# Loads reordered, a layer's weights spread, v and output tiles alternated, conversions brought forward, in an eight-core encoder step

### What does this kernel compute?

```python
for i in range(4):
    h = rmsnorm(x, norm_g[i])
    if i in (0, 3):      # p = h @ pool_in_w, width 2E
        y = einsum(windowed_means(u) - u, w_grp) * scale
    elif i == 1:         # a, gl, z = split(h @ conv_in_w), width 3E
        y = silu(layernorm(depthwise_conv31(a * sigmoid(gl)) + b))
    else:                # u, v, z = split(h @ sgu_in_w), width 3E
        y = u * (tril(w_s) @ layernorm(v) + b_s)     # in chunks of 128 rows
    x = x + (y * silu(z)) @ out_w
return rmsnorm(x, final_g), states
```

### What was edited?

Five edits, of which the diff shows the core:

- In group 0 the sync engine issues the loads of group 1's first rows at step 0, ahead of the remaining f32 weights, and the last rows of group 1 ahead of the first out-weight loads, which now wait for step 15.
- A new layer's in-weight chunks are allowed one more a step from its first group's step 0 on, in every layer; and in the convolution `put` and `get` are issued ahead of the weight loads of the step.
- In the gating groups but the first, output tiles stand between v tiles on all engines. `vtile` is the body of the old `vrows` loop for one tile, `vstat` and `vaggr` are the two halves of the old `vstats`.
- In convolution groups 1 to 10 seven chunks are converted a group in place of four, so that all 116 are done with that layer.
- In the last gating group the tables for the states are loaded at step 11 in place of 5.

```diff
+V_OUT = ((1, 0, (0,)), (1, 1, ()), (1, 2, (1,)), (1, 3, (2, 3)),
+         (2, 0, (4,)), (2, 1, (5,)), (2, 2, (6,)), (2, 3, (7,)))
...
             else:
                 vrows(n, 0, 0)
-            vrows(n, 1, 1)
-            row_sum(n - 2)
-            out(n - 1, 0, 2, n)
-            out(n - 1, 1, 3, n)
...
-                out(n - 1, m, 3 + m, n)
-                if m == 4 and g == 0:
...
+                row_sum(n - 2)
+                for c, q, ms in V_OUT:
+                    vtile(n, c, q, 1 if c == 1 else 4)
+                    for m in ms:
+                        out(n - 1, m, 2 + m + (m > 1), n)
...
             vrows(n, 0)
-            vrows(n, 1)
+            if n == 2 * NG:
+                vrows(n, 1)
             row_rs(n - 2)
             row_sq(n - 1, 0)
             row_sq(n - 1, 1)
-            vrows(n, 2)
+            vrows(n, 2 if n == 2 * NG else 1)
             for m in range(2, 8):
+                if m == 7 and n > 2 * NG:
+                    vrows(n, 2)
                 row_sq(n - 1, m)
...
             vstats(n, 0)
-            vstats(n, 1)
-            out(n - 1, 0)
-            out(n - 1, 1)
-            vstats(n, 2)
             if g == 0:
+                vstats(n, 1)
+                out(n - 1, 0)
+                out(n - 1, 1)
+                vstats(n, 2)
                 w.wait_ge(d_sgu, "all")
                 for hd in range(4):
...
                         vec_sb.sem, vec_sb.add("wm"))
-            for m in range(2, 8):
+            else:
+                for c, q, ms in V_OUT:
+                    vstat(n, c, q)
+                    if q == 3:
+                        vaggr(n, c)
+                    for m in ms:
+                        out(n - 1, m)
+            for m in range(2, 8) if g == 0 else ():
                 out(n - 1, m)
-                if g == 0 and m == 4:
...
-                if st % 4 == 0:
+                if g == 0 and st % 4 == 0:
                     stage(6 + 4 * (n - 1) + st // 4 + 1)
+                if g and st % 2 == 0:
+                    stage(50 + 7 * (g - 1) + st // 2 + (st < 14))
...
-            if g == GL:
-                order = order[:(8, 16, 6)[nl - 1]]
-            elif nl == 1:
-                order = order[:10 + 2 * pos]
+            order = order[:(8, 16, 6)[nl - 1] + (0 if g == GL else max(pos, 0))]
...
-            for j in {4: (0, 1, 2), 5: (3, 4), 6: (5, 6), 7: (7, 8), 8: (9, 10), 12: (11,), 13: (12, 13), 14: (14, 15)}.get(s, ()):
+            for j in {5: (3, 4), 6: (5, 6), 7: (7, 8), 8: (9, 10), 12: (11,), 13: (12, 13), 14: (14, 15)}.get(s, ()):
                 xn_load(1, j)
...
             for s in range(16):
                 if n == 0:
+                    if s == 0:
+                        for j in range(3):
+                            xn_load(1, j)
                     for i in {0: (9, 10, 11, 12), 2: (13,), 4: (14, 15, 16), 5: (17,), 6: (18,), 8: (19,)}.get(s, ()):
                         first_load(i)
-                if n or s >= 14:
+                if n:
                     step(n, s)
                 if n and s >= 2 and s % 2 == 0:
...
                     first_rows(s)
+                    if s == 15:
+                        step(n, s)
...
         def conv(n):
             g = n % NG
             for st in range(16):
-                step(n, st)
                 if g == GL and st < 15:
                     stc_load(n, st + 1)
                 put(n, st)
                 if st >= 1:
                     get(n, st - 1)
+                step(n, st)
...
-                if g == GL and pos == 5:
+                if g == GL and pos == 11:
                     w.wait_ge(mm_tile, (n, "v", 11))
```

More of the change, by code:

```diff
@@ L518, in conv, with vtile, shift @@
             ln_sum(n)
+        def vtile(n, c, q, pos):
+            key = (n, "v", 4 * c + q)
+            take(key)
+            for sl in (2 * q, 2 * q + 1):
+                w.wait_ge(d_win[sl], (2, sl))
+            for k in range(8):
+                w.wait_ge(vec_sb, (n, "h", k))
+                inst = e.matmul(bank(key, 512), lhsT=h[:, n % 2, k, 128 * c:128 * c + 128],
+                                rhs=win[:, 2 * q:2 * q + 2, k * 256:(k + 1) * 256], start=(k == 0), stop=(k == 7))
+            inst.then_inc(mm_tile.sem, mm_tile.add(key))
+            for sl in (2 * q, 2 * q + 1):
+                win_used[2, sl] = (key, (n, pos))
         def vrows(n, c, pos):
             for q in range(4):
[L522 to L532, removed]
+                vtile(n, c, q, pos)
+        def shift(n):
+            key = (n, "b", 0)
+            take(key)
+            w.wait_ge(vec_sb, "wm")
+            for hd in range(4):
+                inst = e.matmul(bank(key, 128, hd * 128), lhsT=ones_e[:, :], rhs=wm[:, hd, :],
+                                start=True, stop=True)
+            inst.then_inc(mm_tile.sem, mm_tile.add(key))
         def gating(n):
@@ L543, in gating @@
                         vrows(n, 0, 0)
+                vrows(n, 1, 1)
+                row_sum(n - 2)
+                out(n - 1, 0, 2, n)
+                out(n - 1, 1, 3, n)
+                vrows(n, 2, 4)
+                for m in range(2, 8):
+                    out(n - 1, m, 3 + m, n)
+                    if m == 4:
+                        shift(n)
             else:
                 vrows(n, 0, 0)
-            vrows(n, 1, 1)
-            row_sum(n - 2)
-            out(n - 1, 0, 2, n)
-            out(n - 1, 1, 3, n)
-            vrows(n, 2, 4)
-            for m in range(2, 8):
-                out(n - 1, m, 3 + m, n)
-                if m == 4 and g == 0:
[L554 to L560, removed]
+                row_sum(n - 2)
+                for c, q, ms in V_OUT:
+                    vtile(n, c, q, 1 if c == 1 else 4)
+                    for m in ms:
+                        out(n - 1, m, 2 + m + (m > 1), n)
             for ct in range(16):
@@ L1161, in conv, with vstat, vaggr @@
                     hrow(n + 1, 7)
+        def vstat(n, c, q):
+            if n > 2 * NG and q == 0:
+                w.wait_ge(act_sb, (n - 1, "vnb", c))
+            key = (n, "v", 4 * c + q)
+            w.wait_ge(mm_tile, key)
+            if c == 0 and q == 0:
+                w.wait_ge(vec_sb, "bst")
+            elif q == 0:
+                w.wait_ge(vec_sb, (n, "vvar", c - 1))
+            e.bn_stats(out=bst[:, q * 6:(q + 1) * 6], in_=bank(key, 512)).then_inc(
+                vec_sb.sem, vec_sb.add((n, "vst", c)))
         def vstats(n, c):
-            if n > 2 * NG:
-                w.wait_ge(act_sb, (n - 1, "vnb", c))
             for q in range(4):
[L1167 to L1174, removed]
+                vstat(n, c, q)
+            vaggr(n, c)
+        def vaggr(n, c):
             w.wait_ge(vec_sb, (n, "vst", c))
@@ L1181, in states @@
         def states(n, c, q):
-            w.wait_ge(d_tab[0], q)
+            w.wait_ge(d_tab[0], 3)
             w.wait_ge(act_ps, (n, "v", 4 * c + 3))
```

### Where does the old version spend its time?

One profiled execution on the slowest core, in us unless ns is written; L12 is line 12 of the kernel. 1 busy time (PEld: TensorE's weight loads), 2 busy tenths in 40 slices (PEclk: granted clock), 3 DMA queues, 4 the chain that ended last, 5 costly groups with the idle time before them and its releaser, 6 DMA issues.

```text
span 3918.3 us, 80778 instructions; the slowest of 8 cores (3874.6 to 3918.3 us)
## 1 busy us (share of the span) xinstructions
PE 3698.3 (94%) x26574; PEld 2127.7 (54%) x26574; DVE 2366.9 (60%) x3835; ACT 1539.8 (39%) x3536; POOL 976.1 (25%) x1032
## 2 busy tenths in 40 slices
PE   6799999969999999999977999999999899999997
PEld 2455555635555555555534555555555455555554
DVE  4567666635667776666654644445555556676765
ACT  4344444423444444444344222222223234434342
POOL 0333333224444444444321111211000001111111
PEclk8899999989999999999988999999999999999998
DMA  8788888898877777878786555554333644444444
GB/s 258 153 201 201 193 200 192 202 256 198 182 176 170 171 167 175 188 176 189 173 188 186 137 123 132 137 145 127 102 100 96 183 165 136 135 158 128 160 136 167
DMA packets 440904, 652.35 MB, mean 166 GB/s; under 512 B 50992, under 2 KB 379056, under 8 KB 437936
## 3 DMA queue, kind: packets, MB, share of 16 engines
q1 hardware_dynamic: 373680, 586.34, 52.0%
q0 software_dynamic: 66816, 60.85, 13.1%
HBM read 609.63 MB, written 159.00 MB: 196 GB/s over the span
## 4 chain that ended last, share of the span: by engine, by line
PE 77%; DMA 10%; DVE 4%; issue 3%; SPq 2%; POOL 2%; ACT 2%; DVEq 0%; ACTq 0%; POOLq 0%
PE ps L393 45%; PE ps L407 18%; PE ps L528 6%; PE ps L482 5%; DMA asc<-uni 2%; DMA xw<-xr 2%; DMA xn<-xT 2%; DMA xr<-xw 2%; DMA uni<-stconv 1%; PE ps L375 1%; SPq L1635 1%; DVE big L1010 1%; PE ps L422 1%; PE ps L569 1%; POOL accl L1321 1%
## 5 line engine op out<-in xcount | busy, mean ns | idle before, releaser
L393 PE MATMUL ps<-h,win 128*128 128x384 bf16 x12672 | 2173.5, 328 | 58.7 <-DVE h L937 23.2
L393 PEld LDWEIGHTS ps<-h,win 128*128 128x128 bf16 x12672 | 1227.0, 98 | 911.1 <-issue 140.4
L1332 POOL TENSOR_TENSOR accn<-accn,sq 128x384 f32<-128x384 f32 x308 | 307.7, 999 | 2149.7 <-ACT sq L639 1281.3
L407 PE MATMUL ps<-ymA,wr 128*128 128x384 bf16 x4224 | 723.9, 327 | 6.9 <-DMA wr<-wq 6.9
L407 PEld LDWEIGHTS ps<-ymA,wr 128*128 128x128 bf16 x4224 | 410.2, 98 | 299.1 <-issue 33.9
L1363 POOL TENSOR_TENSOR uni<-par 128x1024 bf16<-128x1024 f32 x176 | 353.0, 2008 | 514.2 <-PE ps L482 514.2
L1010 DVE TENSOR_TENSOR_SCAN big<-big 128x399 f32<-128x399 f32 (+1 forms) x264 | 312.3, 1183 | 158.4 <-ACT hp L696 139.7
L639 ACT ACTIVATE sq<-xr 128x384 f32<-128x384 f32 x231 | 120.4, 522 | 605.3 <-DVE xr L953 597.3
L482 PE MATMUL ps<-uni 128*32 128x384 bf16 (+1 forms) x5632 | 276.7, 338 | 52.6 <-DMA uni<-asc 40.3
L953 DVE TENSOR_TENSOR xr<-ps,xr 128x384 f32<-128x384 f32 x264 | 146.2, 554 | 290.4 <-PE ps L407 201.1
L1058 DVE TENSOR_TENSOR accl<-accl,big 128x384 f32<-128x384 f32 x154 | 206.2, 1339 | 143.6 <-ACT big L739 135.8
(11 more groups left out here) (136 smaller groups left out, 3076.7 us busy)
## 6 DMA issues: line engine op xcount, KB each, us to landing
wr<-wq SPq DMA_DIRECT2D x376, 512.0 KB, 5.4
uni<-asc SPq DMA_DIRECT2D x640, 97.8 KB, 3.9
wq<-wst POOLq DMA_DIRECT2D x464, 128.0 KB, 7.1
xw<-xr SPq DMA_DIRECT2D x264, 192.0 KB, 5.6
xn<-xw SPq DMA_DIRECT2D x264, 192.0 KB, 4.2
xr<-xw SPq DMA_DIRECT2D x264, 192.0 KB, 4.5
xn<-xT SPq DMA_DIRECT2D x160, 192.0 KB, 5.3
win<-wq SPq DMA_DIRECT2D x60, 512.0 KB, 8.7
```

Source lines behind the costliest of these rows:

```text
L393: inst = e.matmul(bank(key, T), lhsT=win[:, sl, k * 256 + (ct % 2) * 128:k * 256 + (ct % 2) * 128 + 128], rhs=h[:, n % 2, k, :], start=(k ...
L407: inst = e.matmul(bank(key, T), lhsT=wr[:, s, k * 128:(k + 1) * 128], rhs=ym[:, k, :], start=(k == 0), stop=(k == 15))
L1332: e.tensor_tensor(out=accn[:, :], in0=accn[:, :], in1=sq[:, q % 2, :], op=ALU.add).then_inc(gps_sb.sem, gps_sb.add(("fsqd", q)))
```

### What were the times without the change?

| | |
|---|---|
| median of 3 runs | 3917.82 us (3913.44 to 4530.26) |
| profiled execution, its own time | 3919.88 us |
| its span, slowest core (core 7) | 3918.3 us |
| spans of the 8 cores | 3874.6 to 3918.3 us |
| PE busy | 3698.3 us, 94% |
| VectorE, ScalarE, GpSimd busy | 60%, 39%, 25% |
| mean granted TensorE clock, core 7 | 0.978 |
| queue of the sync engine, share of 16 DMA engines | 52.0% |

### Did it help?

The kernel needs nearly the same time, 0.43% less.

The changed kernel is slightly faster: ratio 0.9957 of the time before, 95% interval 0.9937 to 0.9978, which is about 17 us. The forecast was 38 us less. The profiled execution took 3900.18 us; its cores span 3863.7 to 3898.6 us, against 3874.6 to 3918.3 us before.

What follows compares the result with a forecast made beforehand. The prediction took TensorE to bound the kernel nearly everywhere, leaving only idle time at layer edges to win: 19 + 25 + 2 - 8 = 38 us off 3917.8, so 3880 us, range 3848 to 3922 us.

Steps and rivals of the forecast that it cites:

- The start: Layer 0, group 1: out-weight loads moved behind the last rows win back 15 us of TensorE's wait, plus 4 us for the clock.
- The entry of the convolution: First convolution group: one in-weight chunk a step, behind the shifted rows, wins 22 us, plus 3 us for the clock.
- The conversions in the convolution: Ten convolution groups: three more conversions each lift the DMA share from 0.76 to some 0.88; 8 us lost.
- The prediction's rival: Convolution's ten groups become DMA bound, TensorE loses 10 us a group beyond the gains: about 3970 us; no separate chance given.
- freed DMA time put at nothing: Gating layer: DMA time freed there was counted as worth nothing.
- 2 us for letting v and output tiles alternate: Gating layer: alternating v and output tiles acts in groups where TensorE is already full; 2 us gained.

### Why was the prediction wrong?

The forecast was 38 us less, 3880 us. Measured were 17 us less (ratio 0.9957, interval 0.9937 to 0.9978). The direction was right, the size was less than half.

**Main cause of the outcome.** The first convolution group is held by the load on the DMA engines, so the new order of loads brought 3 us there where 25 us were forecast; and the conversions cost about as much in the convolution as the gating layer gained by losing them. From slowest core to slowest core the span fell by 19.7 us: 14 us in the first layer, 14 us in gating groups 1 to 9 (798.6 to 785.1 us), because no conversions run there any more, 6 us in gating group 10 and 6 us in the three groups at the edges of the convolution, less 19 us in convolution groups 1 to 9 and 1 us in the last layer. Of the first layer's 14 us, 8 are in its group 1 (7.4 us on the median core); the other 6 lie within what its cores differ by. On the median core the conversions cost 15 us in convolution groups 1 to 9 (997.6 us before, 1012.5 us after). With four conversions a group put back, those groups fell to 999.5 us, 14 to 17 us below the kernels timed beside it, while gating groups 1 to 9 spread again from 785.1 to 791.8 us by core and the gating layer's first group took 144.3 us against 137 us. With the old order of v and output tiles put back instead, gating groups 1 to 9 took 778.0 us on all cores. So it is the absence of conversions that evened out the gating layer. The net of moving them is within what the comparison of whole kernels can tell: ratio 0.9971 with four a group, 0.9957 with seven.

**The start, forecast 19 us, measured 7 us in group 1 of the first layer.** The mechanism was right: the last rows of group 1 stood in the sync engine's order behind out-weight loads that wait for conversions. With those loads alone put back ahead of the rows, group 1 took 87.1 us again, against 80.1 us in the changed kernel. The size was wrong. I took 15 us of a 23.2 us wait of TensorE for the rows as removable, and 4 us for the clock on top. The granted clock did rise, from 0.70 to 0.83 in 120 to 160 us on the slowest cores, but the wait for the rows only fell to 15.2 us, and group 1 at 80.1 us is still 15 us above the 64.7 us of the next one.

**The entry of the convolution, forecast 25 us, measured 3 us (119.7 to 117.0 us).** This is the step that failed, and the largest error. The prediction quoted a DMA share of 0.94 to 0.99 and then charged the idle time to the order of the loads: two 512 KB chunks a step ahead of the shifted rows. The same chunks, rows and conversions still pass the same 16 engines in this group, and with one chunk a step, behind the rows, the share stayed at 0.95 to 1.03 from 820 to 900 us, where before it had dropped to 0.86 at 880 us. That the load on the engines holds the group was shown by taking its four conversions out: it fell from 117 to 100.2 us. Four conversions are 17.6 us of all engines, and they cost TensorE 17. The stores of the rows also landed sooner then, in 6.2 us in place of 8.0, and each read-back waits for its store; that run does not separate the two ways. The order of the loads has a smaller worth: with all the chunks at once, but the rows still first, the group took 124.0 us, against 118 us in kernels timed beside it. Why so little of these 6 us shows between the kernels before and after is open; the traces compared are of different executions, and the cores of one execution differ by up to 12 us in this group.

The Trainium skill says in DMA: Bandwidth & Descriptors, under Queues, rings and completion order, that each engine takes turns packet by packet among the queues that have work for it. By that rule a chunk being converted takes turns with a row in any order of issue. The landing times of 8.0 us with conversions and 6.2 us without agree with it, though fuller engines would give the like under other rules too.

**The conversions in the convolution, forecast 8 us, measured 15 us.** The share went from 0.79 to 0.89 in 1050 to 1950 us, about as forecast (0.88), and the engine time was right (28.2% of 900 us for 56 conversions is 4.5 us each). The two stretches, first the kernel before on core 7, then the changed kernel on core 2 (busy us of each engine from TensorE on, then granted clock, DMA share, GB/s):

```profile
1050.00:1950.00 900.00, 892.67 (x8317) 504.46 (x8314) 608.10 (x915) 417.60 (x778) 382.14 (x318) 1.00 0.79 176
```

```profile
1050.00:1950.00 900.00, 882.40 (x8239) 497.90 (x8237) 598.55 (x907) 414.72 (x771) 423.10 (x408) 1.00 0.89 188
```

The term was mis-sized for this execution: TensorE lost 10.3 us of busy time in that stretch, nearly all in short waits for shifted rows, where core 7 had none before:

```profile
PE ps L485 <- DMA uni<-asc: 9.9, 8, 3.3
```

Another 4.3 us were lost in group 1 (110.9 to 115.2 us). On another chip two kernels with the same seven conversions, one with the first out-weights ahead of the rows and one with the weights of a step ahead of its rows, took only 1003.4 and 1002.4 us in groups 1 to 9, which is 5 to 6 us above the 997.6 us before. So the forecast of 8 us lies between the two chips, and the DMA share (0.88 there) does not tell them apart. The prediction's rival, a convolution bound by DMA that loses 10 us a group, did not come in these groups. Conversions did cost their full engine time in two groups where TensorE already waited for rows without them: in group 0, and in group 10, where four more added 14 to 16 us at a mean share of only 0.83 without them and 0.90 with them on the slowest cores.

**The gating layer: freed DMA time put at nothing, and 2 us for letting v and output tiles alternate.** Both were wrong. For the first the prediction gave no reason: on the slowest core TensorE was busy 265.37 of 280 us from 2240 to 2520 us, a loss of 15 us that a mean DMA share of 0.53 hides. The rows that show it are waits, the first of VectorE and the second of PE, in the kernel before on core 7, from 2245 to 3030 us:

```profile
DVE xr L953 <- DMA xr<-xw: 61.5, 13, 10.2
```

```profile
PE ps L393 <- DVE xr L953: 11.9, 4, 5.0
```

VectorE waits for residual rows while conversions run, TensorE then waits for VectorE to free its banks, and the changed kernel has neither. The cores of the kernel before agree: on core 4, where VectorE's wait for these rows is 3.1 us in place of 61.5, gating groups 1 to 9 took 778.0 us, against 798.6 us on core 7. The alternation, judged alone, costs where no conversions run: 87.2 us a group with it, 86.4 us without. Most of that is a wait of the input projection's tiles for ScalarE to empty the v tiles, in the changed kernel on core 2:

```profile
PE ps L396 <- ACT big L870: 5.6, 9, 0.9
```

It was not needed for the gain in groups 1 to 9. In group 10, which no conversion touches in any of these kernels, it evens out the cores: 92.8 to 101.8 us before, 91.3 to 98.3 us with the old order put back (seven of the eight at or below 94.2 us), 94.3 us on every core with the alternation. What took the slowest from 101.8 to 98.3 us, with the later loads of the state tables as one candidate, was not tested.

### What carries over to other kernels?

Before charging a wait to the order of the loads, add up what the DMA engines carry in that stretch. Where the share was already 0.95 or more, a better order was worth 6 us at most here, and taking four conversions out was worth 17 us, their own engine time. Background transfers belong where the bottleneck engine does not yet wait for transfers: there a conversion cost 0.2 to 0.6 us of the 4.4 us it takes. Their cost is read from waits and from the slowest core, since a mean share of 0.5 can hide waits of 10 us. In an in-order issuing engine, put a load that waits for a slow producer behind the loads that others already wait for.

### What did the runs show of the hardware that was not expected?

- A DRAM-to-DRAM conversion of a 128 x 2048 chunk from f32 to bf16 took 4.4 to 4.5 us of all 16 engines. It cost TensorE 4.3 us in the convolution's first group (17 us for four, at a share of 0.96) and 3.5 to 4 us in its last (14 to 16 us for four, at 0.83 to 0.90), where TensorE already waited for rows. In the groups between, where it did not, the share went from 0.79 to 0.89 and a conversion cost 0.5 to 0.6 us on one chip (14 to 17 us for 27) and 0.2 us on another (5 to 6 us).
- The cores of one execution differ by more than the change is worth: gating groups 1 to 9 lay 22 us apart by core before (778.0 to 799.7 us), and 0 apart once no conversions ran there. With seven conversions a group, convolution groups 2 to 9 took 888.2 to 902.4 us by core in one execution and 897.8 to 926.7 us in another; with four, 886.6 to 890.3 us.
